# Fillers behind the rank products, a split remainder and a shorter index compare

### What is the reference?

```python
def _moe(h, router_w, router_b, w_gate_up, b_gate_up, w_down, b_down):
    ...
    t = h.reshape(n_tok, d)
    logits = t.astype(jnp.float32) @ router_w.astype(jnp.float32) + router_b.astype(jnp.float32)
    top_val, top_idx = lax.top_k(logits, TOP_K)          # 4 of 32 experts
    gates = jax.nn.softmax(top_val, axis=-1)
    flat_e = top_idx.reshape(-1).astype(jnp.int32)
    order = jnp.argsort(flat_e)
    ...
    gu = jnp.einsum('nrd,ndf->nrf', xb, w_gate_up[block_e]) + b_gate_up[block_e][:, None, :]
    gate = jnp.minimum(gu[..., :EXPERT_FF], SWIGLU_LIMIT)
    up = jnp.clip(gu[..., EXPERT_FF:], -SWIGLU_LIMIT, SWIGLU_LIMIT)
    act = (up + 1.0) * gate * jax.nn.sigmoid(SWIGLU_ALPHA * gate)
    y = jnp.einsum('nrf,nfd->nrd', act, w_down[block_e]) + b_down[block_e][:, None, :]
    ...
    out = jnp.einsum('tkd,tk->td', y_assign, gates.astype(y.dtype))
```

### Which lines change?

Fourteen filler products are issued behind the rank products. The remainder of the second 128 tokens is computed in two halves of 512 columns, the first ahead of the router's logits, the second behind the selection; its counter goes to three. The comparison of the indices reads the 32-bit integers themselves, without the cast to float. The negated maxima of both token tiles are computed by one instruction, behind the selection.

```diff
--- before.py
+++ after.py
@@ -49,7 +49,7 @@
 JOBS = 17
 JOB_SLOT = 2
 SORT_STEPS = 12
-ROUTER_STEPS = 17
+ROUTER_STEPS = 15
 SPARE_STEPS = 10
 LIST_STEPS = SPARE_STEPS + 22
 ATANH_TERMS = 9
@@ -222,7 +222,6 @@
         pairs = pflat[:, 3 * SEQ:3 * SEQ + TT * 2 * E].rearrange("p (t k e) -> p t k e", t=TT, k=2)
         top = sb("top", TT, 8)
         tix = sb("tix", TT, 8, dt=U32)
-        tif = sb("tif", TT, 8)
         ntop = sb("ntop", TT)
         ptop = sb("ptop", TT, TOPK)
         psum4 = sb("psum4", TT)
@@ -311,7 +310,7 @@
         lg_ps, rt = counter("logits", 1), counter("router_steps", ROUTER_STEPS)
         rt_act = counter("router_exp", 2)
         gT_ps, gT_ok = counter("gates_transposed", 1), counter("gatesT_copied", 1)
-        x0_ok, x1_ok = counter("x_first_part", 2), counter("x_second_part", 2)
+        x0_ok, x1_ok = counter("x_first_part", 2), counter("x_second_part", 3)
         bsrc_in, brow_ok = counter("b_gate_up_landed", 16), counter("bias_rows_steps", 6)
         rk_ps, rk_ok = counter("ranks_product", 1), counter("ranks_steps", 2)
         sort_ok, sort_ps = counter("sort_steps", SORT_STEPS), counter("sort_products", 2)
@@ -705,6 +704,7 @@
                 pe.matmul(bank[6][0:E, 3 * E:3 * E + 1], sel[:, 0, :], all_b[:, 0:1], start=True, stop=False)
                 pe.matmul(bank[6][0:E, 3 * E:3 * E + 1], sel[:, 1, :], all_b[:, 0:1], start=False, stop=True
                           ).then_inc(rk_ps.sem, 1)
+                keep_warm(3, 14)
 
                 def turn_gates():
 
@@ -801,7 +801,7 @@
 
 
                 pe.wait_ge(*x0_ok.at(l, 2))
-                pe.wait_ge(*x1_ok.at(l, 2))
+                pe.wait_ge(*x1_ok.at(l, 3))
                 pe.wait_ge(*sm_ok.at(l, 1))
                 for c in range(4):
                     gather(0, None, c, b=c)
@@ -1164,10 +1164,10 @@
                         dve.tensor_scalar(hT[:, k, t * P:t * P + P], bank[4 + b][:, dt * SEQ + t * P:dt * SEQ + t * P + P],
                                           pb[:, G2 + k:G2 + k + 1], None, ALU.mult).then_inc(hT_dve.sem, 1)
 
-                def rest_of_tokens(t):
+                def rest_of_tokens(t, cols):
                     dve.wait_ge(*x0_ok.at(l, t + 1))
-                    dve.scalar_tensor_tensor(xs2[:, 1, t, :], x[:, t, :], rstd[:, 2 + t:3 + t], xs2[:, 0, t, :],
-                                             ALU.mult, ALU.subtract).then_inc(x1_ok.sem, 1)
+                    return dve.scalar_tensor_tensor(xs2[:, 1, t, cols], x[:, t, cols], rstd[:, 2 + t:3 + t],
+                                                    xs2[:, 0, t, cols], ALU.mult, ALU.subtract)
 
                 added(8, 2)
                 added(9, 2)
@@ -1175,7 +1175,7 @@
                 x_turned(0, 1)
                 x_turned(0, 3)
                 added(10, 2)
-                rest_of_tokens(0)
+                rest_of_tokens(0, slice(0, D)).then_inc(x1_ok.sem, 1)
                 x_turned(1, 1)
                 added(11, 2)
                 x_turned(1, 3)
@@ -1192,8 +1192,9 @@
 
                 def settle():
                     dve.wait_ge(*rt.at(l, rs[0]))
+                dve.wait_ge(*rstd_ok.at(l, 4))
+                rest_of_tokens(1, slice(0, D // 2)).then_inc(x1_ok.sem, 1)
                 dve.wait_ge(*lg_ps.at(l, 1))
-                dve.wait_ge(*rstd_ok.at(l, 4))
                 for t in range(TT):
                     step(dve.scalar_tensor_tensor(lg[:, t, :], bank[1][:, t * E:t * E + E], rstd[:, 2 + t:3 + t],
                                                   pb[:, RB:RB + E], ALU.mult, ALU.add))
@@ -1203,17 +1204,15 @@
                 alone(dve, *rt.at(l, 4))
                 for t in range(TT):
                     step(dve.max_index(tix[:, t, :], top[:, t, :], lg[:, t, :]))
-                    step(dve.tensor_scalar(ntop[:, t:t + 1], top[:, t, 0:1], -1.0, None, ALU.mult))
-                settle()
-                step(dve.tensor_copy(tif[:, :, :], tix[:, :, :]))
                 settle()
                 step(dve.tensor_tensor(hot, iota_e.unsqueeze(1).unsqueeze(1).broadcast_to([P, TT, TOPK, E]),
-                                       tif[:, :, 0:TOPK].unsqueeze(3).broadcast_to([P, TT, TOPK, E]), ALU.is_equal))
+                                       tix[:, :, 0:TOPK].unsqueeze(3).broadcast_to([P, TT, TOPK, E]), ALU.is_equal))
                 settle()
                 step(dve.tensor_tensor(pairs, hot[:, :, 0:2, :], hot[:, :, 2:4, :], ALU.add))
                 settle()
                 dve.tensor_tensor(sel[:, :, :], pairs[:, :, 0, :], pairs[:, :, 1, :], ALU.add).then_inc(rk_ok.sem, 1)
-                rest_of_tokens(1)
+                step(dve.tensor_scalar(ntop[:, :].unsqueeze(2), top[:, :, 0:1], -1.0, None, ALU.mult))
+                rest_of_tokens(1, slice(D // 2, D)).then_inc(x1_ok.sem, 1)
 
                 def gate_steps():
 
@@ -1642,7 +1641,7 @@
                 half_squares(1)
                 x_turned(1, 2)
                 first_part(1)
-                act.wait_ge(*rt.at(l, 8))
+                act.wait_ge(*rt.at(l, 9))
                 for t in range(TT):
                     act.activation(ptop[:, t, :], top[:, t, 0:TOPK], ACT.Exp, bias=ntop[:, t:t + 1],
                                    accum_out=psum4[:, t:t + 1]).then_inc(rt_act.sem, 1)
```

### What does the profiler show before the change?

The page is one execution under the profiler, slowest core; times in us unless marked ns, Lnnn a source line. Parts: engine busy times, 40 slices in busy tenths (PEclk is TensorE's granted clock), DMA queues, the critical chain, the costliest instruction groups (busy, mean ns, idle before and its releaser), DMA issues.

```text
span 729.4 us, 9561 instructions
## 1 busy us (share of the span) xinstructions
PE 688.4 (94%) x3394; PEld 338.0 (46%) x3394; DVE 312.0 (43%) x825; ACT 164.5 (23%) x401; POOL 68.7 (9%) x94
## 2 busy tenths in 40 slices
PE   6999999899999999995999999989999999999966
PEld 3476444635444424342345855545544444234512
DVE  2278653554533412222253866445544333122303
ACT  2014433222111201121221144241211221121202
POOL 1046112000000000000011551310000000000000
PEclk9999999999999999998999998999999999999979
DMA  9990574188999999999799209632979999999992
GB/s 348 435 395 1 227 309 172 68 359 330 394 425 425 429 425 426 425 423 425 317 424 432 112 0 400 266 110 90 423 319 403 428 422 425 423 426 423 427 422 97
DMA packets 25041, 241.22 MB, mean 331 GB/s; under 512 B 2784, under 2 KB 3168, under 8 KB 4768
## 3 DMA queue, kind: packets, MB, share of 16 engines
q1 hardware_dynamic: 24992, 240.58, 79.7%
HBM read 239.52 MB, written 1.05 MB: 330 GB/s over the span
## 4 chain that ended last, share of the span: by engine, by line
PE 82%; DMA 11%; DVE 3%; SPq 1%; issue 1%; ACT 1%; DVEq 0%
PE bank L755 25%; PE bank L784 11%; DMA ring<-experts 10%; PE bank L532 8%; PE bank L631 8%; PE bank L727 7%; PE bank L544 6%; PE bank L796 5%; PE bank L558 4%; PE bank L769 1%; PE bank L614 1%; PE bank L745 1%; DMA x<-x_in 1%; PE bank L600 1%; PE bank L585 1%
## 5 line engine op out<-in xcount | busy, mean ns | idle before, releaser
L755 PE MATMUL bank<-ring,tokens 128*64 128x512 f32 (+1 forms) x704 | 191.7, 610 | 0.0
L1372 DVE TENSOR_SCALAR slot_home<-bank 128x256 fp32r<-128x256 f32 x26 | 11.0, 425 | 201.2 <-PE bank L771 201.2
L784 PE MATMUL bank<-ring,act_turned 128*64 128x512 f32 (+1 forms) x352 | 95.9, 598 | 0.9 <-ACT act_turned L1663 0.9
L755 PE MATMUL bank<-slot,tokens 128*64 128x512 f32 (+1 forms) x192 | 92.8, 625 | 0.0
L755 PEld LDWEIGHTS bank<-ring,tokens 128*64 128x64 f32 (+1 forms) x704 | 52.5, 128 | 72.1 <-issue 72.1
L755 PE MATMUL bank<-gate_up_slot,tokens 128*64 128x512 f32 (+1 forms) x160 | 75.3, 626 | 0.0
L1663 ACT COPY act_turned<-bank 128x256 f32<-128x256 f32 x26 | 9.7, 372 | 276.1 <-PE bank L771 276.1
L727 PE MATMUL bank<-selection,token_parts 128*128 128x256 f32 x448 | 68.5, 300 | 3.6 <-DVE selection L1243 3.6
L727 PEld LDWEIGHTS bank<-selection,token_parts 128*128 128x128 f32 x448 | 59.2, 198 | 21.9 <-issue 21.7
L631 PE MATMUL bank<-area,hT 128*128 128x512 f32 x128 | 61.6, 620 | 0.2
L532 PE MATMUL bank<-ring,hT 128*128 128x512 f32 x128 | 56.9, 602 | 0.3
(11 more groups left out here) (279 smaller groups left out, 839.8 us busy)
## 6 DMA issues: line engine op xcount, KB each, us to landing
ring<-experts SPq DMA_DIRECT2D x38, 2048.0 KB, 20.7
ring<-experts SPq DMA_DIRECT2D x56, 1024.0 KB, 19.6
gate_up_slot<-experts SPq DMA_DIRECT2D x10, 2048.0 KB, 22.5
slot<-experts SPq DMA_DIRECT2D x10, 2048.0 KB, 12.9
ring<-w_in SPq DMA_DIRECT2D x16, 1152.0 KB, 16.2
slot<-experts SPq DMA_DIRECT2D x16, 1024.0 KB, 12.2
hT<-experts SPq DMA_DIRECT2D x10, 1024.0 KB, 21.4
area<-w_out SPq DMA_DIRECT2D x2, 4096.0 KB, 29.7
```

The lines of the kernel that those rows point to most:

```text
L755: mm = pe.matmul(bank[0][c:c + w, :], xT[:, p.par, k, p.off + c:p.off + c + w], up_w[slot_of(j)][:, k * 2 * FF:(k + 1) * 2 * FF], start=False,
L784: mm = pe.matmul(bank[1 + h][c:c + w, :], ag[:, k, c:c + w], down_w[slot_of(j)][:, k * D + h * 512:k * D + h * 512 + 512], start=(k == 0), ...
L1372: dve.tensor_scalar(home[:, :], bank[2][:, 0:SEQ], 0.0, None, ALU.is_gt).then_inc(home_ok.sem, 1)
```

### How long did it take before?

| what | before |
|---|---|
| median of 3 runs (lowest to highest) | 730.35 us (729.49 to 732.19) |
| the profiled execution: own time, span | 731.17 us, 729.4 us |
| busy share of the span | PE 94%, PEld 46%, DVE 43%, ACT 23%, POOL 9% |
| chain that ended last, by engine | PE 82%, DMA 11%, DVE 3% |
| largest DMA parts of that chain (start, length) | 237.64, 22.66 us; 316.16, 26.36 us; 673.92, 25.54 us |
| second layer, last rank product to first gather product | 492.12 to 494.07 us |
| second layer, first gather: products of the first quarter; of the other three | from 494.07, 2.05 us; from 496.20, 3.58 us |
| granted clock, 494.0 to 497.0; 497.0 to 498.5; 498.5 to 500.0 | 0.50; 0.91; 1.00 |
| second layer, first gate-up product with expert weights | 500.60 us |
| first layer, the same start | 142.28 us |

### Did it help?

Run time went down by 0.62%.

The changed kernel took 725.26 us (median of 12 runs, 721.86 to 726.75). The kernel before, run beside it, took 729.85 us (median of 12 runs, 724.97 to 732.19, the three runs above among them), half a microsecond less than the 730.35 us of those three. The ratio is 0.9938, with a 95% interval of 0.9921 to 0.9955. Times 729.85 us that is 4.5 us less, between 3.3 and 5.8. The two profiled spans differ by 729.4 - 723.8 = 5.6 us.

A forecast was written before the change was run, and what follows sets the result against it. The prediction took the chain of waits from the router on to be TensorE and expert DMA; 0.6 us (earlier start) plus 1.1 us (clock) made 1.7 us a layer, 3.4 us in all: 727.0 us, range 725.5 to 729.6.

The forecast's parts named there:

- VectorE chain: Between router logits and first gather: without cast and negations, remainder half moved ahead of the logits, ranks come 0.7 us earlier.
- Fourteen fillers behind the rank products: Ahead of the gather: fillers last 1.6 us, end 0.1 us after the selection is ready and leave no hole.
- The clock: In the gather's first 3.1 us: full instead of half clock, less 0.3 to 0.5 us lost waiting for transposes, gains 1.1 us.
- Sum of 1.7 us a layer: Per layer's router: 0.6 us from the earlier start plus 1.1 us from the clock, reaching the end whole, twice.
- The total: Whole kernel: 3.4 us saved over both layers, giving 727.0 us, range 725.5 to 729.6.
- The chances: Whole kernel: 0.4 for faster by over 0.5%, 0.54 for within 0.5%, 0.06 for slower.

The follow-up runs named there:

- the VectorE part alone: The changed kernel without its fourteen fillers, against the kernel before: ratio 0.9933 (0.9905 to 0.9961; 8 runs).
- the compare alone: The kernel before with only the index compare and the negation of the change, no fillers and the remainder whole: ratio 0.9995 (0.9975 to 1.0015).

### Why was the prediction wrong?

The main cause of the measured 4.5 us is the router stretch, from the short fillers to the first gate-up product: it went from 12.60 to 10.84 us in each layer, 3.5 us in all. Of the 1.76 us, 0.78 us are the step that takes up the tokens' ranks coming earlier (5.22 to 4.44 us behind the first filler) and 0.98 us are TensorE's clock staying at 1.00 (2.4 GHz) through the gather where it had fallen to 0.50 (1.2 GHz); with the fillers alone, no VectorE step moved, the stretch went from 12.60 to 11.62 us. The time itself fell by more than these 3.5 us, by an amount that the spread of the runs can hold: the point on the total below has it.

- VectorE chain, forecast 0.7 us. The cast and two negations leave the path, and half of the 1.28 us remainder (the second part of the second 128 tokens) goes into a 0.79 us hole. Right in mechanism and, by some luck, in size: the ranks came 0.78 us earlier. The terms given, 0.35 us for the cast and negations, 0.65 for the half and 0.1 given back, add up to 0.9 and not to 0.7. They measured 0.32 (the compare, 3.10 to 2.78 us behind the first filler), 0.54 (1.28 to 0.74) and 0.07. The split, whose price the sum left out, is not free: 0.75 + 0.74 us for 1.28. The Trainium skill, "VectorE: DVE Perf Modes", section "The TRN2 errata", says that one large tile pays the fixed latency once and many small ones pay it per tile; the trace agrees, with 0.21 us for the second piece.
- Fourteen fillers behind the rank products that end with the ready selection at a cost of 0.1 us. Right: the gather starts 5.66 us behind the first short filler with them and 5.59 without, both with the VectorE part; before it was 6.38, so it starts 0.72 us earlier, forecast 0.6.
- The clock, forecast 1.1 us net a layer, by the fillers. Right in size: from the gather's start to the first gate-up product it took 5.17 us instead of 6.22, 1.05 us less, and 0.98 us less with the fillers alone. The cause was put too simply, as the VectorE part also shortens the hole in which TensorE waits, from 1.79 to 1.33 us, and that can be enough. With the VectorE part and no fillers the clock stayed in both layers of the one trace, and the stretch was 10.84 and 10.83 us as well. With the split remainder alone (hole 1.26 us) it fell in one layer (12.16 us) and stayed in the other (11.09 us). Over all traces: with fillers the clock stayed in 6 of 6 stretches; without, it stayed in 3 of 4 with a hole of 1.26 to 1.33 us and in none of 6 with one of 1.79 to 1.86 us. The traces alone can't say what the fillers add to the VectorE part. The granted clock of all timed launches says more: its mean was 0.984 in the 31 launches with fillers, with the VectorE part or without, 0.979 in 60 of the kernel before, 0.981 in 8 with the VectorE part alone and 0.980 in 12 with the split alone. An estimate from these means, the low level being half the clock: with the VectorE part alone a launch spends (0.984 - 0.981) x 726 / 0.5, some 4 us, more at the low clock than with fillers, so its trace, with no fall in either router, was probably a lucky one. Eight launches are few, and their times don't tell the two apart (ratios 0.9933 and 0.9926, with intervals 0.0053 wide or more).
- Sum of 1.7 us a layer, passed on whole to the end. For the router stretches right as far as it can be seen: 1.76 and 1.77 us. Between the two router stretches lie 344.16 and 344.57 us after the change and 345.80 and 344.12 before; behind the second 228.4 and 230.3 us, and 229.1 and 230.2 before. The expert loads gave nothing back beyond that spread.
- The total. This step failed: 3.4 us taken off 730.35 us as the whole change of the time, with everything outside the router stretches and the spread of the start put at nothing, and a range that ended at 725.5. The measured median was 725.26 us. Half a microsecond of the miss is the start, since the kernel before took 729.85 us when it ran beside the changed one. The rest is 4.5 us against 3.5 us in the router stretches. The interval of 3.3 to 5.8 us holds 3.5, so this last microsecond is not resolved, and its cause stays open. Chance is enough for it: outside the router stretches the eight traces took 702.1 to 705.0 us, with 704.2 and 702.7 for the kernel before and 702.1 and 703.5 for the changed one. Two places that vary by themselves are the program ahead of the first router, the same in all but line numbers, with 128.4 to 131.1 us in eight traces, and the last gate-up products, with 8.30 us in one trace of the changed kernel and 9.39 us in the next. Timed once more, the changed kernel was 5.4 us faster (3.4 to 7.3), and without its fillers 4.9 us (2.9 to 6.9), both against 730.91 us for a kernel before that took 729.12 us when it was timed again beside them. So a small part that the change earns outside the routers is not excluded. The range should have been wider for a kernel whose own runs reach from 725 to 732 us.
- The chances put 0.54 on a change within 0.5% and 0.4 on more. It was 0.62% faster, on the less favoured side. A sum of 3.4 us of 730 lay 0.3 us short of that bound, so noise of a microsecond was enough to settle the side.

What stays open: the second layer's mixer took 90.3 and 90.4 us in the two traces of the kernel before and 89.1 to 89.2 us in all six traces of the others. The granted clock shows the difference: from 430 to 460 us its mean is 0.89 in those two and 0.94 in the six, about 3 us less low clock. It also shows that this is no plain gain. From 325 to 365 us, around the wait for expert weights in the first layer, the same two have 0.91 and the six 0.87, about 3 us more; there the gate-up products behind the wait took 8.92 and 8.66 us before, and 9.48 and 9.75 us after. The whole way from the first router to the second, 345.80 and 344.12 us in the two traces before, was 343.84 to 344.60 us in the six, so the second of the two lies among them. One of them is the kernel with the compare alone, which was timed at 0.9995. No run shows why the low clock moved.

### What carries over to other kernels?

Where TensorE waits for a chain of small steps ahead of a dense stretch, price two things: the steps, and the clock of the stretch behind them (here 0.78 and 0.98 us a layer). Moving a long step that the chain does not need into an earlier hole of the same engine shortens both, but a hole that is only shortened may leave the clock to luck (3 of 4 stretches here kept it); fillers that end as the work comes ready (here 0.16 us too soon, or 0.07 us too late) kept it in 6 of 6. When a forecast gain is of the size of the kernel's own spread, cut the trace at fixed marks and compare the stretches. And since one trace may be a lucky one, set the granted clock of all launches beside it.

### What did the runs show that was not expected?

The clock falls at no fixed distance from the idle time. With a 1.79 us hole it fell as the gather began (first quarter 2.05 us) or behind that quarter (1.18 us, and then 4.60 us for the rest); with a 1.86 us hole it fell 2 us into dense work. The Trainium skill, "TensorE: Matmul & The Clock Gate", section "What's actually happening", says that the window of the activity monitor runs freely, so that the same kernel shows different numbers of slow matmuls from run to run, by where its start falls. The traces agree, and in mid kernel: one and the same instruction stream ran 0, 3 or 7 us at the low level in the first layer's mixer. The TensorE windows (stretch, length, busy time, clock, DMA share, GB/s) of the kernel before in its second trace, and then of the split remainder alone, whose programs are the same up to there:

```profile
90.00:92.00 2.00, 1.89 (x16) 1.00 1.00 430
92.00:94.00 2.00, 2.00 (x11) 1.00 0.92 393
94.00:96.00 2.00, 2.00 (x6) 1.00 0.99 418
```

```profile
90.00:92.00 2.00, 2.00 (x13) 0.50 1.11 471
92.00:94.00 2.00, 2.00 (x12) 0.50 1.01 434
94.00:96.00 2.00, 2.00 (x5) 0.56 0.94 397
```

The granted clock is 1.00 throughout in the one and about half in the other. What that costs is seen in the first short filler of the router, which comes at 130.62 us in the one with the low clock and at 128.44 in the other.
